# Two expert stages read their w1 and w3 panels as chunks of 128 adjacent rows

### What does this kernel compute?

```python
def hier_moe(xf, w_rg, b_rg, w_re, b_re, w1, w3, w2):
    # each token row chooses 2 of 32 experts; rows are gathered into blocks of one expert
    ...
    def expert_block(args):
        xblk, e = args
        return (jax.nn.silu(xblk @ w1[e]) * (xblk @ w3[e])) @ w2[e]
    ...
    out = jnp.zeros((T + 1, D), yb.dtype).at[row_tok].add(yb * row_gate[:, None].astype(yb.dtype))
```

### What was edited?

The weights w1 and w3 are seen as chunks of 128 adjacent rows (`RUN = 1`), four to a half. Partition p now holds row p of each chunk, and a half of 1 MiB is 4 pieces of 2 KB to a partition, 256 KB apart in memory, in place of one piece of 8 KB. The number of transfers, their places and their order stay. w2 is cut into two halves of 256 adjacent rows, 2 adjacent rows to a partition: still one piece of 8 KB to a partition. The token rows are turned with adjacent columns (`row_chunk`), and the gated product with a step of 2 elements in place of 4. Instructions of PE keep their number and their shapes.

```diff
+RUN = 1
...
+        def row_chunk(rows, kk):
+
+            return rows.rearrange("s (q p j) -> s q j p", q=KD // RUN, j=RUN)[:, kk // RUN, kk % RUN, :]
...
-                w1, w3 = (A[n][m].rearrange("e (p k) n -> p e (k n)", k=KD) for n in ("w1_2", "w3_2"))
-                w2 = A["w2_2"][m].rearrange("e (p c) n -> p e (c n)", c=4)
+                w1, w3 = (A[n][m].rearrange("e (h q p j) n -> p e h q (j n)", h=2, q=4 // RUN, j=RUN) for n in ("w1_2", "w3_2"))
+                w2 = A["w2_2"][m].rearrange("e (h p j) n -> p e h (j n)", h=2, j=2).unsqueeze(3)
...
-                    return wt[:, bass.ds(e, 1), h * 2048:(h + 1) * 2048]
+                    return wt[:, bass.ds(e, 1), h, :, :]
+
+                def panel_at(dst, src):
+
+                    return dst.rearrange("p (a q n) -> p a q n", a=1, q=src.shape[2])
...
-                    sp.dma_start(expert_raw(m, x).rearrange("p (a n) -> p a n", a=1), src).then_inc(expert_landed[x], 16)
+                    sp.dma_start(panel_at(expert_raw(m, x), src), src).then_inc(expert_landed[x], 16)
...
-                                           hrow[:, t, :].rearrange("s (p k) -> s k p", k=KD)[:, kk, :],
+                                           row_chunk(hrow[:, t, :], kk),
...
-                    rows = xg[0:BLK, par, :].rearrange("s (p k) -> s k p", k=KD)
                     for kk in range(KD):
-                        mm = pe.transpose(ps[:, 0, kk * BLK:(kk + 1) * BLK], rows[:, kk, :], ident[0:BLK, 0:BLK])
+                        mm = pe.transpose(ps[:, 0, kk * BLK:(kk + 1) * BLK], row_chunk(xg[0:BLK, par, :], kk), ident[0:BLK, 0:BLK])
...
-                    rows = gusb[:, par, :].rearrange("s (p c) -> s c p", c=4)
+                    rows = gusb[:, par, :].rearrange("s (h p j) -> s h j p", h=2, j=2)
                     for c in range(4):
-                        mm = pe.transpose(ps[:, 2, c * P:(c + 1) * P], rows[:, c, :], ident)
+                        mm = pe.transpose(ps[:, 2, c * P:(c + 1) * P], rows[:, c // 2, c % 2, :], ident)
```

More of the change, by code:

```diff
@@ L638, in first_load @@
                 def first_load(x, src):
-                    sp.dma_start(expert_raw(m, x).rearrange("p (a n) -> p a n", a=1), src).then_inc(expert_landed[x], 16)
+                    sp.dma_start(panel_at(expert_raw(m, x), src), src).then_inc(expert_landed[x], 16)
                 def once_load(i, src):
-                    sp.dma_start(once_raw(i).rearrange("p (a n) -> p a n", a=1), src).then_inc(once_landed, 16)
+                    sp.dma_start(panel_at(once_raw(i), src), src).then_inc(once_landed, 16)
                 def up_part(e, j):
@@ L704, in extra_loads @@
                     for j in range(4):
-                        sp.dma_start(extra_raw(m, j).rearrange("p (a n) -> p a n", a=1),
-                                     part((w1, w3)[j % 2], e, j // 2)).then_inc(ex_landed[m], 16)
+                        src = part((w1, w3)[j % 2], e, j // 2)
+                        sp.dma_start(panel_at(extra_raw(m, j), src), src).then_inc(ex_landed[m], 16)
                     for h in range(2):
-                        sp.dma_start(extra_raw(m, 4 + h).rearrange("p (a n) -> p a n", a=1),
-                                     part(w2, e, h)).then_inc(ex_landed[m], 16)
+                        src = part(w2, e, h)
+                        sp.dma_start(panel_at(extra_raw(m, 4 + h), src), src).then_inc(ex_landed[m], 16)
                 sp.wait_ge(extra_ready, m + 1)
@@ L1316, in moe @@
                         pe.wait_ge(ex_gathered[m], 16 * i + 16)
-                        rows = xg[0:BLK, 0, :].rearrange("s (p k) -> s k p", k=KD)
                         for kk in range(KD):
-                            mm = pe.matmul(ps[:, 0, kk * BLK:(kk + 1) * BLK], rows[:, kk, :], ident[0:BLK, 0:BLK],
+                            mm = pe.matmul(ps[:, 0, kk * BLK:(kk + 1) * BLK], row_chunk(xg[0:BLK, 0, :], kk), ident[0:BLK, 0:BLK],
                                            start=True, stop=True)
```

### Where does the old version spend its time?

The page is one execution under the profiler, slowest core; times in us unless marked ns, Lnnn a source line. Parts: engine busy times, 40 slices in busy tenths (PEclk is TensorE's granted clock), DMA queues, the critical chain, the costliest instruction groups (busy, mean ns, idle before and its releaser), DMA issues.

```text
span 2495.5 us, 37267 instructions
## 1 busy us (share of the span) xinstructions
PE 2314.0 (93%) x14806; PEld 1624.4 (65%) x14806; DVE 1281.4 (51%) x2038; ACT 689.8 (28%) x945; POOL 110.7 (4%) x203
## 2 busy tenths in 40 slices
PE   8999999989999989999969999999988789988988
PEld 7888798879888788888765444333375644333333
DVE  5556655555556655572464566555578532111112
ACT  4334543343334543352221110000046411100100
POOL 1000100000000000000000000000000000000000
PEclk9999999999999999999989999999999989999999
DMA  9774538756765367742367999999932479999997
GB/s 327 254 250 147 154 110 272 244 186 226 260 224 160 96 234 270 255 148 88 91 227 288 407 404 411 409 409 409 388 116 85 184 277 410 413 408 410 415 417 307
DMA packets 237088, 673.23 MB, mean 270 GB/s; under 512 B 25709, under 2 KB 165245, under 8 KB 183584
## 3 DMA queue, kind: packets, MB, share of 16 engines
q1 hardware_dynamic: 213584, 642.82, 69.0%
q0 software_dynamic: 8208, 13.46, 1.9%
q10 hardware_dynamic: 15168, 15.16, 1.9%
HBM read 674.57 MB, written 4.29 MB: 272 GB/s over the span
## 4 chain that ended last, share of the span: by engine, by line
PE 68%; DMA 19%; DVE 7%; DVEq 2%; ACT 2%; issue 1%; ACTq 1%; SPq 0%
DMA raw<-in_w 19%; PE ps L739 14%; PE ps L740 14%; PE ps L741 14%; PE ps L1197 10%; PE ps L1215 4%; PE ps L753 2%; PE ps L1268 2%; PE ps L780 2%; DVE w_lo L1969 1%; PE ps L1190 1%; PE ps L1168 1%; PE ps L1207 1%; PE ps L1409 1%; PE ps L1417 1%
## 5 line engine op out<-in xcount | busy, mean ns | idle before, releaser
L1969 DVE TENSOR_TENSOR w_lo<-raw,w_hi 128x2048 fp32r<-128x2048 f32 x180 | 411.1, 2289 | 329.1 <-ACT w_hi L1459 328.6
L739 PE MATMUL ps<-t_hi,w_hi 128*128 128x256 f32 (+1 forms) x1568 | 455.9, 291 | 4.5 <-DVE w_lo L1969 4.4
L1459 ACT CAST w_hi<-raw 128x2048 fp32r<-128x2048 f32 x180 | 342.0, 1905 | 409.4 <-PE ps L741 394.3
L740 PE MATMUL ps<-t_lo,w_hi 128*128 128x256 f32 (+1 forms) x1568 | 453.9, 289 | 0.0
L741 PE MATMUL ps<-t_hi,w_lo 128*128 128x256 f32 (+1 forms) x1568 | 451.0, 288 | 0.0
L739 PE MATMUL ps<-w_hi,t_hi 128*128 128x256 f32 (+1 forms) x1088 | 350.4, 322 | 9.9 <-DVE t_lo L1969 7.7
L741 PE MATMUL ps<-w_hi,t_lo 128*128 128x256 f32 (+1 forms) x1088 | 349.6, 321 | 0.0
L740 PE MATMUL ps<-w_lo,t_hi 128*128 128x256 f32 (+1 forms) x1088 | 349.6, 321 | 0.0
L739 PEld LDWEIGHTS ps<-t_hi,w_hi 128*128 128x128 f32 x1568 | 296.4, 189 | 24.6 <-issue 13.4
L2683 DVE SCALAR_TENSOR_TENSOR work<-ps,work 128x512 f32<-128x512 f32 x64 | 48.0, 751 | 499.2 <-PE ps L1215 499.2
L741 PEld LDWEIGHTS ps<-t_hi,w_lo 128*128 128x128 f32 x1568 | 297.3, 190 | 4.6
(11 more groups left out here) (352 smaller groups left out, 2594.2 us busy)
## 6 DMA issues: line engine op xcount, KB each, us to landing
expert_ahead<-in_w SPq DMA_DIRECT2D x188, 1024.0 KB, 24.2
raw<-in_w SPq DMA_DIRECT2D x128, 1024.0 KB, 23.4
work<-in_w SPq DMA_DIRECT2D x60, 1024.0 KB, 25.6
work<-in_w_mod SPq DMA_DIRECT2D x32, 1536.0 KB, 6.6
raw<-in_ffn_w_gate SPq DMA_DIRECT2D x44, 1024.0 KB, 9.0
raw<-in_ffn_w_up SPq DMA_DIRECT2D x44, 1024.0 KB, 10.1
raw<-in_ffn_w_down SPq DMA_DIRECT2D x44, 1024.0 KB, 4.9
raw<-in_w_in SPq DMA_DIRECT2D x18, 1024.0 KB, 5.3
```

The costliest lines, as they stand in the source:

```text
L739: pe.matmul(dst, a[0], b[0], start=start, stop=False)
L740: pe.matmul(dst, a[0], b[1], start=False, stop=False)
L1459: act.copy(slot(j)[0], src).then_inc(w_hi_ready, 1)
L1969: return dve.tensor_tensor(dst, src, hi.bitcast(F32), ALU.subtract)
```

### How long did it take before?

| | us |
|---|---|
| median of 3 runs | 2499.73 (2496.23 to 2500.72) |
| the profiled execution | 2497.31 |
| its span, first to last instruction | 2495.5 |
| PE busy | 2314.0 (93%) |
| DVE busy | 1281.4 (51%) |
| ACT busy | 689.8 (28%) |

### Did it help?

New time over old: 1.014, so slower.

| | before | after |
|---|---|---|
| median of 4 runs, us | 2499.39 (2496.23 to 2500.72) | 2532.06 (2530.39 to 2538.99) |
| ratio | | 1.014, 95% interval 1.0128 to 1.0153 |
| the profiled execution, us | 2497.31 | 2538.99 |
| its span, us | 2495.5 | 2537.2 |

The kernel became slower by 33 us, or 1.4% (the median of before now has one run more than the prediction's, 2499.73). The profiled execution of after is the slowest of its four, so the two spans differ by 41.7 us and not by 33.

The account below looks back on a forecast made before the run. The prediction took the DMA engines, full for 417 and 419 us in the two expert stages, as the bound. 2497.3 for the profiled execution + 29 - 8 = 2518.3, with 2.4 us to the median 2521; range 2496 to 2545.

Parts of the forecast that it names:

- the forecast's own range: Whole kernel: 2506 to 2538 us, from terms of 20 to 41 less 3 to 12; chance 0.62.
- What bounds the kernel: Expert stages: full DMA engines are the bound for 417 and 419 us, at 409 and 402 GB/s; PE's savings there are lost.
- Part 1: w1 and w3 loads in the full stretches: 2 KB pieces cost 137 ns for each of 212 transfers, +29 us.
- upper end of 41: Piece term for w1 and w3 loads at its dearest: 212 transfers at 192 ns, 41 us.
- price by single packets: w1 and w3 loads: single packet times give 8.0 ns for a further piece, 192 ns for a transfer, kept as upper end.
- lower end of nothing: Piece term for w1 and w3 loads at its cheapest: 0 us, since 4 KB ran as fast as 8 KB.
- Part 2: first_rows, between the routing and each stage's first block: adjacent columns make its products shorter, -8 us.
- Part 3: turn and turn_gu inside the blocks: at most 0.5 us of PE a block, booked at nothing; up to 30 us if PE-bound.
- Rival 1: w1 and w3 loads: piece size is free, only the turned rows count, 2492 us; chance 0.14, unsplit pieces included.
- the case of unsplit pieces: w1 and w3 loads: the pieces are not split at all; ends at 2492 us, counted within Rival 1's chance of 0.14.
- Rival 2: w1 and w3 loads: cost real but small, 60 ns a transfer, the two terms cancel, 2505 down to 2497 us; chance 0.14.
- Rival 3: w1 and w3 loads: 2 KB no better than 1 KB, streams 256 KB apart, 2558 us; chance 0.10 with what lies below.

Follow-up runs that it names:

- e7: Kernel before with half the bytes of each expert part loaded, in one 4 KB piece, and PE multiplying with them twice: 2442.43 us (0.9775).
- e1: Kernel after with the turning of the kernel before, so the changed loads alone (w1 and w3 in 2 KB pieces): 2544.07 us against 2496.96 (1.0186).
- e6: On e1, each 2 KB piece of w1 and w3 cut in two of 1 KB: 2614.97 us (1.0468).
- e3: Kernel after with RUN = 2: w1 and w3 in 4 KB pieces, token rows turned with a step of 2: 2502.36 us (1.0019).
- e2: Kernel after with the loads of the kernel before (8 KB in one piece), so the changed turning alone: 2490.16 us (0.997).
- e8: As e7 (half the bytes), with token rows turned by adjacent columns and the gated product with a step of 2: 2406.18 us (0.9632).
- e5: On e1, the 2 KB pieces 4 KB apart in memory in place of 256 KB: 2541.62 us against 2497.79 (1.0177).
- e9: Kernel before with 2 KB pieces for w1 and w3 of each stage's first two blocks only, and first_rows with adjacent columns: 2488.86 us against 2498.46 (0.9964).
- e4: Kernel after with RUN = 4: w1 and w3 in one 8 KB piece, token rows turned with a step of 4: 2497.42 us (1.0005).

### Why the prediction came out as it did

The forecast was 2521, the measured median 2532; the direction and the mechanism held, and one term was too small. That the two are only 11 us apart is in part luck: the term was short by 15 to 18 us, and between the two profiled executions the forecast of +21 met +41.7. The lower end of the forecast's own range is a slip of 2 us: 2499.7 + 20 - 12 makes 2508, not 2506.

**What bounds the kernel** was read rightly. The windows named the DMA engines where the chain spoke for PE, and e7 confirms it: half the bytes, 55 us less. One detail was off: the loads of the second stage end some 10 us before 2487, so the full stretches were some 826 us, and their rate in the second was 412 and not 402. The forecast of 395 GB/s and 14 us more for each stage met 387 and 391 GB/s and +24 and +21 us.

**Part 1, the term of the pieces, failed in size**: +29 us as predicted, +45 in the two executions, +47 in e1 (+44 within the stages). It lay even above the upper end of 41. The count of 212 transfers stands, since the packets of after show some 210 of them in the full stretches, and between the two pages the packets under 8 KB grow by 131,072, which is 256 x 512, for both stages with their first loads. At that count 47.1 us is 222 ns for a transfer, where I had 137. The price was wrong, and with it the step that gave it. I took the rates of the 1 KB stretches in the earlier trace rows for those of full engines. They were short stretches of 2 and 4 us. The slices of the second one, 640 to 644 in the kernel before, show it:

```profile
GB/s 338 369 389 389 379 399 389 379 399 379 389 389 369 399 389 379 379 369 389 358 348 328 338 338 358 338 358 389 328 348 338 338 338 379 502 338 317 317 317 348
```

Its first half runs at some 380 GB/s and its second at some 340, so the lower rate was there to be read. The parts of e6 show the same two rates in one tensor: one loaded alone, ahead of the stage, ran at 385 to 388 GB/s (the second to fifth of these slices of 1185 to 1200), and in the long stretch they ran at 350.

```profile
GB/s 177 385 385 388 388 369 202 57 0 0 0 0 0 0 0 0 0 0 0 0 0 52 120 169 147 311 390 382 371 390 303 153 5 0 0 0 0 0 0 0
```

Why the start of a load on empty engines is faster, no run here tells. The price by single packets, 8.0 ns for a further piece, which I set aside as an upper end, was nearer than the price by these rates, 4.6 to 6.8.

Within the long stretches there are 4 us with pieces of one size only (but for 20 to 30 small packets of the gathers). For 4 KB in e3 (1508 to 1512) and 2 KB in after (2292 to 2296) they are

```profile
DMA packets 430, 1.64 MB, mean 411 GB/s; under 512 B 29, under 2 KB 29, under 8 KB 430
...
DMA packets 782, 1.55 MB, mean 387 GB/s; under 512 B 29, under 2 KB 29, under 8 KB 781
```

One engine then needs 16 x 8192 / 411 = 319 ns for 8 KB in two pieces, 339 in four (387) and 374 in eight (350, e6), against 311 in one piece (422). That is 8, 9.4 and 9.1 ns for each further piece. For 2 KB it makes 28 x 8 = 225 ns for a transfer, and 0.225 x 212 = 48 us. (The mean of 387 over the whole first stretch of after is another number that happens to be the same: it has the 8 KB pieces of w2 and the gathers in it, and its counterpart in before is 409.) The times of the runs say much the same:

| pieces in 8 KB | run | cost of the loads, us | for each further piece, ns | cost within the stages, us |
|---|---|---|---|---|
| 2 | e3 | 12.2 | 7.2 | 12.0 |
| 4 | e1 | 47.1 | 9.3 | 43.6 |
| 8 | e6 | 117.2 | 9.9 | 118.5 |

(cost / (212 x 8) / further pieces; e3's with the 6.8 us of e2 added, or 7.0 within the stages. With the 4 us of its intervals e3's price is 5 to 10 ns.) The 4 KB row, at 422 like 8 KB, had been the ground for a lower end of nothing; over the full stretches 4 KB does cost, 12 us. That row was of another tensor on another queue; since the 411 of e3 is also from 4 us, the length of the sample alone does not explain it, and what does stays open. The rule of the Trainium skill that spoke against this term ("DMA: Bandwidth & Descriptors", "Specifications": line rate from 512 B on) is not borne out here: 1, 2 and 4 KB all ran under the rate of 8 KB, by 17%, 8% and 3% (350, 387 and 411 against 422).

**Part 2, `first_rows`**, was right: 8.6 and 6.2 us expected, 9.4 and 6.4 measured; -8 expected, -6.8 in e2 and -7.8 in the two executions. What was next in line moved up with it, as said: the first product of the stage came 10.1 us after the start of `first_rows` (1311.52 to 1321.61), where it had come after 16.3.

**Part 3, the turning inside the blocks**, booked at nothing: right. The transposes did get shorter, 1.09 to 0.71 us, and the product's turning did not. The gain for a block was 0.38 us where I had allowed 0.5. Its cover was the DMA; e7 and e8 take the cover away, and 24 us appear, of the 30 named as the limit.

**The rivals.** Rival 1 (the piece size is free) falls with e1, and so does the case of unsplit pieces, by the packet count. Rival 2 (small cost, cancelled) is what happened at 4 KB (e3, +5.4), not at 2 KB. Rival 3 (2 KB as dear as 1 KB, from scatter) falls with e5 and e6: 256 KB apart costs no more than 4 KB apart, and 1 KB costs 70 us more than 2 KB.

### What carries over to other kernels?

Where the windows show the DMA engines at a share of 1 for hundreds of us, each extra piece of a transfer has a price that goes straight to the end, here 7 to 10 ns on an engine for each; multiply it by the number of pieces before changing a layout for the sake of another engine. Take that price from inside a stretch in which the engines have been full for a while, and from the same kind of load if there is one, since the first 2 us of a short load made it look half as dear (4.6 ns against 9). And where a layout helps one short step on the critical chain only, change it for the data of that step alone, as e9 does: the dearer loads then lie where the engines have room.

### What did the runs show of the hardware?

The time that PE takes to read its fixed operand (the one that it loads before it multiplies, here the token rows) depends on the element step, and not in the same way in every instruction. In the products of `first_rows`, 64 of them, a step of 1 or 2 takes 9.4 us and a step of 4 or 8 takes 15.2 and 15.5. That agrees with the Trainium skill's page "SBUF — State Buffer", in the section on the DMA port swizzle, which asks for two accesses in a line of 16 bytes: a step of 2 float32 has two, a step of 4 has one. The same passage goes on to count 4 float32 as a stride that is free; a step of 4 took 15.2 us here and was not. The transposes of line 1198 go another way: eight take 0.71 us with adjacent columns, 1.17 with a step of 2 and of 4 (e3, e4), and 1.09 with a step of 8. There a step of 2 is no better than 4, and both are worse than 8, which the page's rule does not give; by the measurement only adjacent columns are cheap in a transpose. Why, no run here tells.

The DMA engines show a share of 1.04 with pieces of 2 KB and 1.07 with 1 KB (windows of e6 at 356 and 360 GB/s) while their rate falls, so a share over 1 is no sign of more bytes.
